# Zero rows and padding keys on the context cores of a diffusion-transformer step, and another order of the cores

## The diff under test

A context core's own inputs are now zero where they aren't needed: keys 128 to 511, the residual input of the 96 tokens that it doesn't own, and its copies of the cached keys and values. Three factors per core keep those rows zero later: the modulation's shift is multiplied by 0 for keys beyond the first 128 (so ScalarE does the first 128 and the rest in two instructions), the first LayerNorm's 1/sd is multiplied by 0 for tokens not owned, and in `h2` VectorE multiplies each 128x512 tile by a row of zeros and ones before ScalarE copies the high part. On latent cores all factors are 1. The factors come in two more loads. Latent and context parts are placed alternately: latent on cores 0, 2, 4, 6, context on 1, 3, 5, 7. The waits on the constants count one load more.

```diff
@@ -19,6 +19,7 @@
 
 NCORES = 8
 LAT_CORES = 4
+PLACED = (0, 4, 1, 5, 2, 6, 3, 7)
 P = 128
 D = 2048
 KD = D // P
...
@@ -605,6 +609,8 @@
 
                     pool.wait_ge(w_used, used_after("kr", 0, 0))
                     pool.wait_ge(h_ready, KD)
+                    pool.wait_ge(cond_spread, 2)
+                    pool.dma_start(ones[:, :], keptrow).then_inc(keep_in, 16)
                     pool.dma_start(KTt[:, :, 2 * P:], kcT).then_inc(caches_in, 16)
                     pool.dma_start(krT[0:ROPE, LAT:], krcT).then_inc(krc_in, 16)
                     own.link(nc.gpsimd.memset(krT[ROPE:P, :], 0.0))
@@ -641,7 +647,8 @@
         def _(act):
             own = Chain(act, act_own)
             A = nc.scalar.activation
-            for dst, src in ((bmods[:, :], bmodc), (idt[:, :], ident), (lns[:, :, :], lncol), (latgs[:, :, :], latg)):
+            for dst, src in ((bmods[:, :], bmodc), (idt[:, :], ident), (lns[:, :, :], lncol), (latgs[:, :, :], latg),
+                             (keep[:, :], kept)):
                 act.dma_start(dst, src).then_inc(consts_in, 16)
             act.dma_start(eyes[:, :], rowpick).then_inc(eyes_in, 16)
             for half in range(2):
@@ -699,8 +706,10 @@
                     act.wait_ge(modcol_ready, g + 1)
                     for ks in ((2 * part, 2 * part + 1),):
                         for k in ks:
-                            x = xg[:, g % 2, k, :]
-                            ins = A(x, x, ACT.Identity, scale=mod1_cols(g, 1)[:, k:k + 1], bias=mod1_cols(g, 0)[:, k:k + 1])
+                            first, rest = xg[:, g % 2, k, 0:P], xg[:, g % 2, k, P:]
+                            scale = mod1_cols(g, 1)[:, k:k + 1]
+                            A(first, first, ACT.Identity, scale=scale, bias=mod1_cols(g, 0)[:, k:k + 1])
+                            ins = A(rest, rest, ACT.Identity, scale=scale, bias=shift_rest[:, 4 * g + k:4 * g + k + 1])
                         own.link(ins)
                         for k in ks:
                             A(hx[:, :, 0, 4 * g + k, :], two(xg[:, g % 2, k, :]), ACT.Copy).then_inc(h_hi, 1)
@@ -830,7 +839,8 @@
                     for k in range(4):
                         ins = A(h2[:, c % 2, k * P:(k + 1) * P], ps[4 + c][:, k * P:(k + 1) * P], ACT.Identity,
                                 scale=fold_ln[:, 0, 4 * c + k:4 * c + k + 1], bias=fold_ln[:, 1, 4 * c + k:4 * c + k + 1])
-                    own.link(ins)
+                    ins.then_inc(h2_made, 1)
+                    act.wait_ge(h2_kept, c + 1)
                     A(h2h[:, 4 * c:4 * c + 4, :], h2[:, c % 2, :].rearrange("p (k t) -> p k t", k=4), ACT.Copy).then_inc(h2_hi, 1)
                 elif s[0] == "silu":
                     j = s[1]
@@ -934,6 +944,8 @@
                 W.bn_aggr(mv[:, :], stat[:, 0:4 + n, :].rearrange("p c s -> p (c s)")).then_inc(var_ready, 1)
                 dve.wait_ge(sd_ready, n + 1)
                 own.link(W.reciprocal(small[:, 17:18], small[:, 16:17]))
+                if n == 0:
+                    own.link(W.tensor_tensor(small[:, 17:18], small[:, 17:18], keep[:, 0:1], ALU.mult))
                 W.scalar_tensor_tensor(out=small[:, 18:19], in0=mv[:, 0:1], scalar=-1.0, in1=small[:, 17:18],
                                        op0=ALU.mult, op1=ALU.mult).then_inc(norm_ready, 1)
 
@@ -945,7 +957,7 @@
                 elif s[0] == "modcol":
                     g = s[1]
                     if g == 0:
-                        dve.wait_ge(consts_in, 64)
+                        dve.wait_ge(consts_in, 80)
                     dve.wait_ge(mod_summed, SUMS["mod", g, 7] + 1)
                     cols = slice(8 * g, 8 * g + 8)
                     got = msum[:, cols]
@@ -953,6 +965,8 @@
                         W.tensor_tensor(modc[:, 8 * g:8 * g + 4], got[:, 0:4], bmods[:, 8 * g:8 * g + 4], ALU.add)
                         ins = W.scalar_tensor_tensor(out=modc[:, 8 * g + 4:8 * g + 8], in0=got[:, 4:8], scalar=1.0,
                                                      in1=bmods[:, 8 * g + 4:8 * g + 8], op0=ALU.add, op1=ALU.add)
+                        own.link(ins)
+                        ins = W.tensor_scalar(shift_rest[:, 4 * g:4 * g + 4], mod1_cols(g, 0), keep[:, 1:2], None, ALU.mult)
                     else:
                         ins = W.scalar_tensor_tensor(out=modc[:, cols], in0=got, scalar=1.0 if g in (8, 9) else 0.0,
                                                      in1=bmods[:, cols], op0=ALU.add, op1=ALU.add)
@@ -1083,6 +1097,10 @@
                         dve.wait_ge(skr_out, 16)
                     k = slice(4 * c, 4 * c + 4)
                     v = h2[:, c % 2, :].rearrange("p (k t) -> p k t", k=4)
+                    if c == 0:
+                        dve.wait_ge(keep_in, 16)
+                    dve.wait_ge(h2_made, c + 1)
+                    W.tensor_tensor(v, v, ones[:, :].unsqueeze(1).to_broadcast([P, 4, P]), ALU.mult).then_inc(h2_kept, 1)
                     dve.wait_ge(h2_hi, c + 1)
                     W.tensor_tensor(h2l[:, k, :], v, h2h[:, k, :].bitcast(f32), ALU.subtract).then_inc(h2_ready, 1)
                 elif s[0] == "x1":
...
@@ -1573,19 +1591,31 @@
     else:
         first = (core - LAT_CORES) * CTX_OWN
         mine = np.concatenate([f["x_prompt"][0][first:], f["x_prompt"][0][:first]])
-        xk = np.concatenate([mine] * KT_TILES, axis=0)
+        xk = np.concatenate([mine, np.zeros((LAT - P, D), f32)], axis=0)
         cond = f["c_ctx"]
         rope = np.stack([np.ones((LAT, ROPE), f32), np.zeros((LAT, ROPE), f32)])
         masks = np.concatenate([np.zeros((P, P), f32), np.full((P, NA_KEYS - P), BIG, f32)], axis=1)
         maskrow = np.concatenate([np.zeros((1, P), f32), np.full((1, ML_KEYS - P), BIG, f32)], axis=1)
         rpb = np.zeros((P, NH, RPB_RUN), f32)
+    keeps = np.ones((P, 2), f32)
+    xown = xk[0:P]
+    if not latent:
+        keeps[CTX_OWN:, 0] = 0.0
+        keeps[:, 1] = 0.0
+        xown = np.where(np.arange(P)[:, None] < CTX_OWN, xown, f32(0.0))
+    padded = lambda x: x if latent else np.zeros_like(x)
     return {
         "xkeys": xk.reshape(LAT, 4, 4, P).transpose(1, 3, 2, 0),
-        "xown": xk[0:P],
+        "xown": xown,
         "cond": cond.reshape(1, D),
         "rope_keys": np.concatenate([rope[0], rope[1]], axis=1).transpose(1, 0),
         "rope_own": rope[:, 0:P].transpose(1, 0, 2),
         "masks": masks, "maskrow": maskrow, "rpb": rpb,
+        "kept": keeps, "keptrow": np.broadcast_to(keeps[:, 0], (P, P)),
+        "kcT": padded(f["cache_na_k"][0, 0].transpose(2, 1, 0)),
+        "vc": padded(f["cache_na_v"][0, 0].reshape(CTX, NH * P)),
+        "ckvcT": padded(f["cache_mla_ckv"][0, 0].reshape(CTX, KL, P).transpose(2, 1, 0)),
+        "krcT": padded(f["cache_mla_krope"][0, 0].transpose(1, 0)),
     }
 
 
@@ -1598,10 +1628,6 @@
         "bmodc": bcols.reshape(NGROUPS * 8, P).transpose(1, 0),
         "lncol": np.stack(lns, axis=1),
         "latg": np.stack([f[n][0].reshape(KL, P).transpose(1, 0) for n in ("q_a_norm", "kv_a_norm")], axis=1),
-        "kcT": f["cache_na_k"][0, 0].transpose(2, 1, 0),
-        "vc": f["cache_na_v"][0, 0].reshape(CTX, NH * P),
-        "ckvcT": f["cache_mla_ckv"][0, 0].reshape(CTX, KL, P).transpose(2, 1, 0),
-        "krcT": f["cache_mla_krope"][0, 0].transpose(1, 0),
         "swapm": np.tile(np.concatenate([np.eye(ROPE, dtype=np.float32), np.eye(ROPE, dtype=np.float32).reshape(
             ROPE // 32, 2, 16, ROPE)[:, ::-1].reshape(ROPE, ROPE)], axis=1), (2, 1)),
         "ident": np.eye(P, dtype=np.float32),
@@ -1617,7 +1643,7 @@
     f = {k: np.asarray(v) for k, v in inputs.items()}
     shared = {k: np.ascontiguousarray(v) for k, v in _shared_inputs(np, f).items()}
     maps = []
-    for core in range(NCORES):
+    for core in PLACED:
         mine = {k: np.ascontiguousarray(v) for k, v in _core_inputs(np, f, core).items()}
         maps.append({"in_" + k: v for k, v in {**shared, **mine}.items()})
     nc = bacc.Bacc("TRN2", target_bir_lowering=False, num_devices=1)
...
```

More of the change, by code:

```diff
@@ L316, in build @@
 def build(nc, wstream, xkeys, xown, cond, bmodc, lncol, latg, rpb, kcT, vc, ckvcT, krcT, rope_keys, rope_own, swapm,
-          masks, maskrow, ident, rowpick,
+          masks, maskrow, ident, rowpick, kept, keptrow,
           y, s_k, s_v, s_ckv, s_kr):
@@ L339, in build @@
         modc = sb("modc", [P, NGROUPS * 8])
+        shift_rest = sb("shift_rest", [P, KD])
+        keep = sb("keep", [P, 2])
         lns = sb("lns", [P, 4, KD])
@@ L456, in build @@
         x1_ready = sem("x1_ready")
+        keep_in, h2_made, h2_kept = sem("keep_in"), sem("h2_made"), sem("h2_kept")
         xn_turned, h2_hi, h2_ready = sem("xn_turned"), sem("h2_hi"), sem("h2_ready")
@@ L1383, in _ @@
                     pe.wait_ge(kv_ready, KT_TILES)
-                    pe.wait_ge(consts_in, 64)
+                    pe.wait_ge(consts_in, 80)
                     for l in range(KL):
@@ L1473 @@
```

(3 more changed lines are left out.)

## The program it belongs to

```python
def _context_layer(x, mod, ...):             # latent tokens: the same, but with a neighbourhood
    h = x * (1 + sc1) + sh1                  # window, rotary positions and the cached context keys
    na_q, na_k, na_v, q_nope, q_rope, c_kv, k_rope = _project(h, w_in, ...)
    o_na = _attend(na_q, na_k, na_v, NA_SCALE)
    k_nope, v_m = _mla_expand(c_kv, w_kv_b)
    ...
    o_mla = _attend(q_m, k_m, v_m, MLA_SCALE)
    y = _merge_and_ffn(x, o_na, o_mla, mod, w_o, ...)
    return y, na_k, na_v, c_kv, k_rope

def _merge_and_ffn(x, o_na, o_mla, mod, w_o, ln1_g, ln1_b, w_gu, w_down, ln2_g, ln2_b):
    sh1, sc1, g1, sh2, sc2, g2 = mod         # mod = silu(cond) @ w_mod + b_mod, in six parts
    o = jnp.concatenate([o_na, o_mla], axis=-1) @ w_o
    x = _layernorm(ALPHA * x + g1 * o, ln1_g, ln1_b)
    h = x * (1 + sc2) + sh2
    gate, up = jnp.split(h @ w_gu, 2, axis=-1)
    f = (jax.nn.silu(gate) * up) @ w_down
    return _layernorm(ALPHA * x + g2 * f, ln2_g, ln2_b)
```

## Where the time went without the edit

| | |
|---|---|
| time, median of 3 runs (lowest to highest) | 935.42 us (932.32 to 937.02) |
| time of the profiled execution, span of its slowest core | 936.42 us, 934.6 us |
| PE, DVE, ACT busy | 816.1, 751.4, 504.3 us |
| granted clock of the profiled execution, by core | 0.926 0.930 0.926 0.929 0.906 0.902 0.930 0.925 |
| granted clock of core 4 in 50 to 125, 125 to 250, 250 to 370, 370 to 440 us | 0.91, 0.80, 0.80, 0.76 |
| granted clock of core 6 in the same stretches | 0.90, 0.81, 0.90, 0.83 |
| moved by DMA | 307.75 MB, mean 329 GB/s |

### One profiled run, no edit

How to read it: one execution, slowest core, us unless ns; L and a number is a source line. 1 busy time by engine, 2 the same in 40 slices (tenths; PEclk the granted TensorE clock), 3 DMA queues, 4 the chain that set the end, 5 groups by cost and what they waited for, 6 DMA issues and landing times.

```text
span 934.6 us, 9752 instructions; the slowest of 8 cores (923.0 to 934.6 us)
## 1 busy us (share of the span) xinstructions
PE 816.1 (87%) x3710; PEld 649.6 (70%) x3710; DVE 751.4 (80%) x823; ACT 504.3 (54%) x629; POOL 16.1 (2%) x34
## 2 busy tenths in 40 slices
PE   3099799998978889873996999999999999999996
PEld 1087679776957779653775777677776778776786
DVE  2677778878787899898799888789977888787787
ACT  1252355245244333332867767677666777666665
POOL 1000000000021000000000000000000000000000
PEclk9999788888787878876897999999999999999999
DMA  8999999999999999999999999999999999999992
GB/s 262 345 332 338 337 340 337 343 333 339 316 329 329 318 327 346 344 340 336 340 340 346 333 342 342 342 333 342 337 343 340 338 336 342 337 346 336 336 344 87
DMA packets 44496, 307.75 MB, mean 329 GB/s; under 512 B 5601, under 2 KB 5745, under 8 KB 7969
## 3 DMA queue, kind: packets, MB, share of 16 engines
q1 hardware_dynamic: 41906, 298.35, 93.9%
q0 software_dynamic: 1904, 8.63, 3.0%
q10 hardware_dynamic: 640, 0.15, 0.1%
HBM read 305.73 MB, written 1.38 MB: 329 GB/s over the span
## 4 chain that ended last, share of the span: by engine, by line
DMA 39%; PE 35%; DVE 15%; ACT 8%; issue 2%; SPq 0%; ACTq 0%; DVEq 0%
DMA raw<-in_wstream 39%; PE banks L1264 8%; PE banks L1259 7%; DVE raw L886 7%; PE banks L1260 7%; DVE low L878 5%; ACT whi L666 4%; ACT xg L703 1%; PE banks L1203 1%; PE banks L1310 1%; PE banks L1204 1%; PE banks L1137 1%; PE banks L1139 1%; PE banks L1138 1%; PE banks L1210 1%
## 5 line engine op out<-in xcount | busy, mean ns | idle before, releaser
L878 DVE TENSOR_TENSOR low<-raw,whi 128x1024 fp32r<-128x1024 f32 x368 | 433.3, 1222 | 120.0 <-ACT whi L666 119.1
L666 ACT ACTIVATE whi<-raw 128x1024 fp32r<-128x1024 f32 x368 | 370.0, 1052 | 248.9 <-DMA raw<-in_wstream 244.0
L886 DVE SCALAR_TENSOR_TENSOR raw<-raw,condb 128x2048 f32<-128x2048 f32 x96 | 218.5, 2287 | 35.4 <-DMA raw<-in_wstream 24.2
L1259 PE MATMUL banks<-whi,h2h 128*128 128x512 f32 x352 | 144.6, 411 | 9.0 <-ACT whi L666 9.0
L1260 PE MATMUL banks<-whi,h2l 128*128 128x512 f32 x352 | 141.6, 402 | 0.0
L1264 PE MATMUL banks<-low,h2h 128*128 128x512 f32 x352 | 116.1, 411 | 2.2 <-DVE low L878 1.1
L1179 PE MATMUL banks<-whi,hx 128*128 128x512 f32 x176 | 77.5, 440 | 14.3 <-ACT whi L666 14.3
L1259 PEld LDWEIGHTS banks<-whi,h2h 128*128 128x128 f32 x352 | 67.7, 192 | 29.8 <-ACT whi L666 14.4
L1264 PEld LDWEIGHTS banks<-low,h2h 128*128 128x128 f32 x352 | 65.1, 193 | 28.2 <-DVE low L878 14.6
L1260 PEld LDWEIGHTS banks<-whi,h2l 128*128 128x128 f32 x352 | 67.7, 192 | 15.1
L1180 PE MATMUL banks<-whi,hx 128*128 128x512 f32 x176 | 76.0, 432 | 0.0
(11 more groups left out here) (213 smaller groups left out, 1049.4 us busy)
## 6 DMA issues: line engine op xcount, KB each, us to landing
raw<-in_wstream SPq DMA_DIRECT2D x280, 1024.0 KB, 13.5
xg<-in_xkeys POOLq DMA_DIRECT2D x4, 1024.0 KB, 12.7
raw<-in_wstream SPq DMA_DIRECT2D x7, 512.0 KB, 10.7
rpbr<-in_rpb POOLq DMA_DIRECT2D x8, 136.0 KB, 9.4
xs<-in_xown POOLq DMA_DIRECT2D x1, 1024.0 KB, 12.0
out_y<-yT SPq DMA_DIRECT2D x4, 256.0 KB, 2.6
V<-in_vc POOLq DMA_DIRECT2D x1, 512.0 KB, 17.1
KTt<-in_kcT POOLq DMA_DIRECT2D x1, 512.0 KB, 11.9
```

The source lines that it names most:

```text
L666: A(whi[:, m % HALVES, :], raw[:, SLOT[n], x * 1024:(x + 1) * 1024], ACT.Copy).then_inc(hi_ready, 1)
L878: W.tensor_tensor(low_half(n, x), raw[:, SLOT[n], x * 1024:(x + 1) * 1024], whi[:, m % HALVES, :].bitcast(f32), ALU.subtract).then_inc(lo_ ...
L886: W.scalar_tensor_tensor(out=w, in0=w, scalar=1.0, in1=condb[:, :], op0=ALU.mult, op1=ALU.mult, accum_out=msum[:, 8 * g + i:8 * g + i + 1] ...
L1259: mm(out, xh[:, kb + kk, :], hi[:, w], start=first and kk == 0, stop=False)
```

## Timing with the edit

The kernel now needs 0.54% more time.

Timed side by side on one chip, 12 executions each, the changed kernel took 939.99 us (median; 937.62 to 943.58) against 935.79 us (932.32 to 937.26) before. The ratio is 1.0054, 95% interval 1.0041 to 1.0067: slower by 4.2 us. Some executions of the runs further down fell into a slower state, in which the cores of one die show a lower clock: ratios and mean clocks leave these out, while the medians in microseconds count them.

What follows compares the result with a forecast made beforehand. The weight stream was taken to bound the kernel, with a floor of about 922 us. From 935.4 us, plus 1 for delay left over, minus 4 to 5 for the clock, came about 931.5 us, range 924 to 939 us 8 times in 10.

Steps and rivals of the forecast that it cites:

- the weight stream bounds the kernel: Whole kernel: 307.75 MB at 341 GB/s is 902 us; with some 20 us at start and end, the floor is about 922 us.
- let TensorE catch up: After the step before the FFN: TensorE's chunks of 2.8 us catch up with transfers of 3.1 us, leaving 0 to 1 us.
- The size of the delay: Step before the FFN: each product and its handovers delay ScalarE about 0.9 us, one waits behind a 2.3 us row sum: 4 to 5 us.
- with six buffers of 3 us each it should absorb that delay: Step before the FFN: the queue, full at 343 GB/s, absorbs ScalarE's 4 to 5 us; 0 to 1 us is left at the end.
- strongest way to end slower: ScalarE's delay outlasts six buffers, the queue idles 4 to 5 us, the clock doesn't move: 940.5 us; slower overall had 0.16.
- The sixteen more ScalarE instructions at the modulation: At the modulation: listed among the work added, with no time given.
- the gain from the clock: Where the clock is 0.8, zero operands may raise it; slowest core could near 928 us; half that gain counted, 4 to 5 us.

## Looking back

### Why the prediction was wrong

The forecast was 931.5 us, between 924 and 939, with faster and unchanged equally likely at 0.42; 940.0 us was measured beside a kernel before at 935.8. **The main cause is the four VectorE products, with their handovers, in the step that makes the FFN's input.** Put alone into the kernel before, they gave a ratio of 1.0054 (1.0035 to 1.0074), the same as the whole change (1.0054); doing each twice gave 1.0079 (1.0056 to 1.0102); with them out of the changed kernel, 1.0020 (1.0006 to 1.0034) was left; with them and the modulation's split into two ScalarE instructions out, 1.0001 (0.9986 to 1.0016).

- That the weight stream bounds the kernel held, and it decides all else. A full queue has no slack to repay a gap: from 550 to 900 us the cores moved 339.8 GB/s before and 340.1 after, so what was lost ahead of it stayed lost. From 500 to 550 us they moved 311.8 instead of 339.4 GB/s, which is 4.1 us. The forecast also let TensorE catch up, with 2.8 us a chunk against transfers of 3.1; but the end waits for the transfers, and those didn't catch up.

- The size of the delay was forecast nearly right: 4 to 5 us on ScalarE, one product behind a 2.3 us row sum. (Its own terms, four times 0.9 and 2.3, add up to 5.9.) The four waits came to 5.3 us, the longest of them 2.90 us, and ScalarE's stretch from the LayerNorm through this step grew from 14.84 to 19.99 us, by 5.15 us.

- **The step that failed is "with six buffers of 3 us each it should absorb that delay".** What six buffers of 3 us can cover, 18 us, was mostly spent already: in the kernel before ScalarE's stretch through the LayerNorm and this very step takes 15 us, the weight queue waited up to 6.2 us for TensorE to free a buffer, and the DMA share of 0.99 to 1.00 hid how little was left. A share of 1.00 says that something is in flight, not how much. What tells it is the time from issue to landing. It was never under 10.3 us before (core 4), and 6.2 us after for a chunk issued into an empty queue (core 6). The difference, about 4 us, is an estimate of the reserve at the thinnest point. With 5.15 us more delay the longest wait became 10.2 us, and on core 6 almost nothing was moved for four to five microseconds. About 1 us of the 5.15 us was absorbed, 4.1 us was lost. That is less absorbed than a reserve of 4 us suggests; part of it can be that the core drained its queue faster than usual, at 401 to 418 GB/s just ahead of the gap, but how the rest was spent no run shows. The forecast's strongest way to end slower had been just this, the delay outlasting the buffers and the clock not moving, with 940.5 us; but ending slower was given a chance of only 0.16. That its time comes so near the 940.0 measured is in part luck: it left out 1.3 us of loss behind the modulations and 0.8 us of gain from the clock.

- The sixteen more ScalarE instructions at the modulation were counted as work added, but given no time of their own. They weren't quite free: the queue's rate fell behind the first and the second modulation, worth 1.3 us on the traces, and 1.0020 (1.0006 to 1.0034) remained with the products out. With the products in, taking the split out gave 1.0053 (1.0031 to 1.0075), no difference that could be resolved. And the 1.0020 with the products out and the 1.0001 with both out come from two chips, and their intervals overlap. So this smaller part is shown by the traces and only bounded by the times.

- **The other term that failed is the gain from the clock, forecast as 4 to 5 us.** (It was called half of the way from 935.4 to 928 us, which is 3.7.) The clock did rise. In 120 to 250 us its mean over the cores went from 0.80 to 0.95. Core 0 in that stretch, before and then after (PE busy first, the clock third from the end):

```profile
120.00:250.00 130.00, 123.10 (x587) 105.03 (x588) 105.94 (x104) 62.34 (x81) 0.53 (x1) 0.80 0.99 335
```

```profile
120.00:250.00 130.00, 116.19 (x607) 95.95 (x608) 108.14 (x109) 64.90 (x89) 0.53 (x1) 0.96 1.00 338
```

  TensorE is busy 6.9 us less, with 20 more matmuls done, and waits instead; the queue moves 338 GB/s for 335. Over the eight cores the mean is 338.2 after 336.2, which is (338.2 - 336.2) x 130 / 336.2 = 0.8 us. TensorE at 0.80 had been busy 95% of the stretch and nearly kept up; there was little to win behind a queue that was almost full. The warning stood in the spans of the kernel before, where core 3 took 932.3 us at a clock of 0.929 and core 5 928.7 us at 0.902. In 250 to 450 us, with 0.85 before and 0.83 after, the clock didn't rise at all.

  The Trainium skill, page "TensorE: Matmul & The Clock Gate", Part 1, has a peak-current limit of 13/16 of the clock, 0.81, for a die on which three cores or more run dense matmuls, and says that all-zero operands don't trip it. The trace agrees on the level: 0.79 to 0.81 in 150 to 250 us before, on all eight cores.

- The terms add up roughly. On the traces the cores lost 4.1 us behind the FFN's input step and 1.3 us behind the modulations, and won 0.8 us by the clock: 4.6 us. The timed medians moved by 4.2 us, and the mean span of the cores in the two profiled executions by 5.4 us, of which 0.8 us is not placed. Over its twelve executions the changed kernel's mean span ran from 931.9 to 936.9 us, so 0.8 us is within what two single executions differ by.

### What to carry to other kernels

In a kernel that streams weights all the time, a small product on another engine is priced by the delay that it puts on the chain of engines that frees the buffers, at the point where the fewest chunks are queued. Before counting on buffers to absorb it, read there the queue's longest wait for a release and the time from issue to landing, and compare that time with what a chunk takes in an empty queue. A DMA share of 1.00 doesn't tell. And a faster clock is worth only the time in which the queue waits for TensorE: compare GB/s at both clock levels first.

### What the runs showed of the hardware that had not been expected

**A core moves more while its neighbour's queue is dry.** In 510 to 520 us of the changed kernel core 2 moved 229 GB/s and core 3 373; in the kernel with each of the four VectorE products done twice, in 530 to 540 us, cores 0 and 1 moved 183 and 358, cores 2 and 3 168 and 360, cores 4 and 5 374 and 210. With both queues full, each core had about 340. The two cores of these lines, of the run with doubled products, 530 to 540 us, core 4 and then core 5:

```profile
530.00:540.00 10.00, 10.00 (x46) 8.10 (x45) 8.49 (x12) 9.05 (x10) 0.00 (x0) 1.00 0.97 374
```

```profile
530.00:540.00 10.00, 10.00 (x40) 7.92 (x40) 8.25 (x8) 6.63 (x7) 0.00 (x0) 0.88 0.66 210
```

Single microseconds reach 401 to 442 GB/s: in 522 to 526 us of the same run core 2 moved 401, 410, 418 and 442, while core 3 moved 25 and then nothing. So part of one core's loss is its neighbour's gain, which is one reason why the loss differs by core. The Trainium skill, page "DMA: Bandwidth & Descriptors", Specifications, gives about 358 GB/s per core as half of a memory stack that two cores share, and 435 GB/s for the way into SBUF; the trace agrees as far as it goes, with 340 GB/s where both are at work, 358 to 374 over 10 us in which one had run dry for a part, and at most 442 in a single microsecond.

**The clock depends on the chip, and on the data.** In the profiled execution of the kernel before, 150 to 250 us ran at 0.79 to 0.81 on all cores. A second chip ran two kernels without any zeros. The one with all the changed kernel's instructions, but every factor one and the data and core order of before, had 0.91 to 0.95 in 100 to 250 us, and 1.00 on all eight cores in 180 to 200 us. The kernel before with nothing but the four products added had 0.81 on cores 2 and 3 in 180 to 200 us, and 1.00 on the other six. The Trainium skill's page "TensorE: Matmul & The Clock Gate", Part 1, has the limit take the whole die once three of its cores run dense matmuls; here it took two cores of a die in one run and none in the other, and the measurement decides. On a third chip, the kernel before averaged 0.916 over cores and executions, the changed kernel without products and split (padding keys a constant, not zero) 0.918, and the changed kernel with doubled products and exact zeros 0.946. In 100 to 250 us of their profiled executions these last two had 0.83 and 0.94, with the cores in the same order; so the zeros are the likely cause of the rise, though the two also differ in products and split. The one with the highest clock was the slowest of the three. And the second chip, with the higher mean clock for the kernel before, 0.946, took 943.99 us for it, the third, with 0.916, took 939.27 us.
